# Stick-breaking attention: triangle and key sums from rounded high and low parts

**Profiler page.** How to read it: one execution, slowest core, us unless ns; L and a number is a source line. 1 busy time by engine, 2 the same in 40 slices (tenths; PEclk the granted TensorE clock), 3 DMA queues, 4 the chain that set the end, 5 groups by cost and what they waited for, 6 DMA issues and landing times.

```text
span 3979.5 us, 52983 instructions
## 1 busy us (share of the span) xinstructions
PE 3847.7 (97%) x21476; PEld 2921.4 (73%) x21476; DVE 2649.8 (67%) x3280; ACT 1914.6 (48%) x2724; POOL 580.9 (15%) x656
## 2 busy tenths in 40 slices
PE   7999999999999999999999879999999999999999
PEld 5776567787776567787763467888888888888887
DVE  3336876677236777644245582889889868898898
ACT  4326765423326775523336543544535655445454
POOL 0001111101001111201028861000000340000010
PEclk9999999999999999999999989999999999999999
DMA  4110100143111100022100011211111101111111
GB/s 173 62 45 24 24 1 1 64 183 117 56 48 35 24 1 1 22 109 71 56 32 1 4 43 43 74 53 64 53 43 65 63 32 53 64 53 50 67 54 64
DMA packets 56148, 208.31 MB, mean 52 GB/s; under 512 B 14561, under 2 KB 15201, under 8 KB 43873
## 3 DMA queue, kind: packets, MB, share of 16 engines
q1 hardware_dynamic: 41648, 150.25, 10.9%
q10 hardware_dynamic: 14256, 54.67, 3.8%
HBM read 188.12 MB, written 12.58 MB: 50 GB/s over the span
## 4 chain that ended last, share of the span: by engine, by line
PE 83%; DVE 9%; ACT 3%; issue 3%; POOL 1%; DMA 1%; SPq 0%; ACTq 0%; DVEq 0%; POOLq 0%
PE ps L1593 30%; PE ps L933 15%; PE ps L1302 3%; PE ps L1157 3%; PE ps L1159 3%; PE ps L1158 3%; PE ps L1023 2%; PE ps L1258 2%; PE ps L1355 2%; PE ps L1243 2%; PE ps L1344 2%; PE ps L1273 1%; PE ps L1040 1%; PE ps L989 1%; PE ps L1398 1%
## 5 line engine op out<-in xcount | busy, mean ns | idle before, releaser
L1593 PE MATMUL ps<-x_piece1hi,w_piece1hi 128*128 128x512 f32 x672 | 262.4, 390 | 0.2 <-DVE x_piece1lo L3259 0.2
L1593 PE MATMUL ps<-x_piece0hi,w_piece0hi 128*128 128x512 f32 x672 | 262.3, 390 | 0.0
L1593 PE MATMUL ps<-x_piece0hi,w_piece0lo 128*128 128x512 f32 x672 | 261.5, 389 | 0.0
L1593 PE MATMUL ps<-x_piece1lo,w_piece1hi 128*128 128x512 f32 x672 | 261.5, 389 | 0.0
L1593 PE MATMUL ps<-x_piece1hi,w_piece1lo 128*128 128x512 f32 x672 | 261.4, 389 | 0.0
L1593 PE MATMUL ps<-x_piece0lo,w_piece0hi 128*128 128x512 f32 x672 | 261.4, 389 | 0.0
L1593 PE MATMUL ps<-x_piece2hi,w_piece2lo 128*128 128x512 f32 x672 | 261.4, 389 | 0.0
L1593 PE MATMUL ps<-x_piece2hi,w_piece2hi 128*128 128x512 f32 x672 | 261.4, 389 | 0.0
L1593 PE MATMUL ps<-x_piece2lo,w_piece2hi 128*128 128x512 f32 x672 | 261.4, 389 | 0.0
L933 PE MATMUL ps<-n_hi_m,w_lo 128*128 128x512 f32 x608 | 238.2, 392 | 0.0
L2678 DVE TENSOR_REDUCE small<-ps 128x1 f32<-128x1024 f32 x128 | 154.7, 1215 | 31.1 <-PE ps L1302 31.0
(11 more groups left out here) (459 smaller groups left out, 10382.1 us busy)
## 6 DMA issues: line engine op xcount, KB each, us to landing
w<-in_wstream SPq DMA_DIRECT2D x87, 1024.0 KB, 5.0
arena<-in_wstream SPq DMA_DIRECT2D x40, 1024.0 KB, 5.0
arena<-in_wstream ACTq DMA_DIRECT2D x16, 1024.0 KB, 5.4
out<-h ACTq DMA_DIRECT2D x32, 256.0 KB, 2.3
h<-in_na_bias ACTq DMA_DIRECT2D x6, 1152.0 KB, 5.2
h<-in_xT SPq DMA_DIRECT2D x2, 2048.0 KB, 12.3
m<-in_wstream SPq DMA_DIRECT2D x4, 1024.0 KB, 16.0
h<-in_xT ACTq DMA_DIRECT2D x4, 1024.0 KB, 11.9
```

The costliest lines, as they stand in the source:

```text
L1593: last = mm(dst[:, e, :], a_part[:, pair, k, f], b_part[:, k, :], start=(n in FRESH and half == 0 and k == 0 and t == 0), stop=(half == 1 ...
```

**Old kernel.**

| what | us |
| --- | --- |
| median of 3 runs (3977.74 to 3985.77) | 3979.51 |
| the profiled execution's own time | 3981.28 |
| its span | 3979.5 |
| busy in the span: TensorE, VectorE, ScalarE, GpSimd | 3847.7, 2649.8, 1914.6, 580.9 |
| busy from 2054 to 2266 us (four windows added): TensorE, VectorE, ScalarE, GpSimd | 200.5, 110.4, 129.9, 163.8 |
| granted clock in those four windows, as a share of 2.4 GHz | 0.97, 1.00, 1.00, 1.00 |
| chain, one unit from 2171.16 us: triangle, key sums, scores, values (4 passes each) | 1.98, 1.01, 1.06, 1.01 |
| gaps before VectorE's maximum, put down to ScalarE's logarithm | 61.4 |

**Computes.**

```python
def stick_breaking_attention(q, k, v):
    ...
    def one_block(args):
        qb, blk = args
        z = jnp.einsum('bhqd,bhkd->bhqk', qb, kf) * scale
        q_pos = blk * Q_BLOCK + jnp.arange(Q_BLOCK)
        causal = key_pos[None, :] < q_pos[:, None]
        log_beta = jax.nn.log_sigmoid(z)
        log_1m_beta = jnp.where(causal, jax.nn.log_sigmoid(-z), 0.0)
        tail = lax.cumsum(log_1m_beta, axis=3, reverse=True) - log_1m_beta
        w = jnp.where(causal, jnp.exp(log_beta + tail), 0.0)
        return jnp.einsum('bhqk,bhkd->bhqd', w.astype(v.dtype), v)
```

**Patch.** The softplus values are split into a high part (a copy rounded to fp32r, by ScalarE) and a low part (the rest, by VectorE), and the triangle and the ones are kept as fp32r. The triangle product and the key sums are made for both parts and added up in PSUM. For the key sums each call now writes all 128 rows: the ones stand in a row of zeros, ones, zeros, so that a slice of it puts the sum of one head in its half. TensorE's order is tails(u), values(u - 1), scores(u + 3), and ScalarE's and VectorE's orders take in the new steps. The three high parts lie in the two weight buffers, so that the load of one later weight block waits for the end of the stage.

```diff
--- before.py
+++ after.py
@@ -150,7 +150,8 @@
 
 LATER = {"product": ("first_sum", 16), "piece_hi": ("lay_sig", 32), "piece_lo": ("lay_gated", 32), "read_act": ("lay_rstd", 6),
          "read_dve": ("df_inverse", 64), "q_sum": ("lay_added", 28), "t_form": ("lay_free", 64), "unit_linear": ("low_done", 48),
-         "unit_done": ("log_done", 48), "n_made": ("lat_hi", 2 * 24), "t_ln": ("lat_lo", 2 * 24), "ple_hi": ("t_hi", 12), "ple_lo": ("t_split", 12)}
+         "unit_done": ("log_done", 48), "n_made": ("lat_hi", 2 * 24), "t_ln": ("lat_lo", 2 * 24), "ple_hi": ("t_hi", 12), "ple_lo": ("t_split", 12), "sp_hi": ("lat_main", 48),
+         "sp_lo": ("lat_ss", 48)}
 LATER.update({f"q_in{i}": (f"ada_first{i}", 32) for i in range(4)})
 
 
@@ -453,6 +454,7 @@
 LAYER_STREAMED = LAYER1_BLOCKS - ADA_BLOCKS
 LATENT_FREED_AT = {LAYER_STREAMED * layer + LAYER_STREAMED - GATE_BLOCKS - OUT_BLOCKS + b: (MLA_H // 2) * (2 * layer + 1) + 2 + b
                    for layer in range(L) for b in range(2)}
+BREAK_FREED_AT = L * LAYER_STREAMED + 8
 DIFFERENTIAL_AT = {LAYER_STREAMED * layer + LAYER_STREAMED - GATE_BLOCKS - OUT_BLOCKS: layer for layer in range(L)}
 
 
@@ -668,11 +670,14 @@
         s5_half, at = region(arena, at, S5_G * S5_GH)
         assert at <= sb_end
         sb_mask, at = region(arena, sb_end, 2, P)
-        sb_tri, at = region(arena, at, P)
+        sb_tri, at = rounded_at("sb_tri", "arena", ARENA, at, P), at + P
         s5_bb, at = region(arena, at, 2, S5_G * S5_GH)
         s5_pow, at = region(arena, at, 2, S5_G * (Q5 + 1))
         s5_turn, at = region(arena, at, 256)
+        sb_ones, at = rounded_at("sb_ones", "arena", ARENA, at, 192), at + 192
         assert at <= ARENA, at
+        sb_lo = rounded_at("sb_lo", "arena", ARENA, sb_at, 3, 2, HALF)
+        sb_hi = [rounded_at(f"sb_hi{i}", f"w{i // 2}", BLK, i % 2 * S, 2, HALF) for i in range(3)]
         s5_c, _ = region(rope_cos, 0, 2, S5_G * S5_GH)
         s5_vec, _ = region(rope_sin, 0, 24, S5_G)
 
@@ -813,6 +818,8 @@
                     sp.wait_ge(sems["acc_ready"], 8 * (j - 1))
                 if j in LATENT_FREED_AT:
                     sp.wait_ge(sems["lat_rs"], LATENT_FREED_AT[j])
+                if j == BREAK_FREED_AT:
+                    sp.wait_ge(sems["av_done"], SB_U)
                 sp.dma_start(w[j % 2][:, :], a["wstream"][STREAMED[j]]).then_inc(sems[f"w_loaded{j % 2}"], 16)
 
             def differential_loads(layer):
@@ -1393,17 +1400,20 @@
                 def tails(u):
                     hp, hf, kt, q0, _ = SB_UNITS[u]
                     width = (hf + 1) * HALF - q0
-                    pe.wait_ge(sems["sp_done"], T.since("sp_done", u + 1))
+                    pe.wait_ge(*on("sp_lo", u + 1))
+                    parts = (sb_hi[u % 3], sb_lo[:, u % 3, :, :])
                     for j in range(2):
-                        last = mm(ps[:, 2 * (u % 3) + j, 0:width], sb_tri, sb_l[:, u % 3, j, 0:width],
-                                  start=False, stop=True, skip_group_check=True)
+                        for x in parts:
+                            last = mm(ps[:, 2 * (u % 3) + j, 0:width], sb_tri[:, :], x[:, j, 0:width],
+                                      start=False, stop=True, skip_group_check=True)
                     last.then_inc(sems["tri_done"], 1)
                     if kt:
                         if SB_LATER[u]:
                             pe.wait_ge(sems["e_done"], T.since("e_done", SB_LATER[u]))
-                        for j in range(2):
-                            last = mm(ps[64 * j:64 * j + 64, 7, 0:width], ones[:, 0:64], sb_l[:, u % 3, j, 0:width],
-                                      start=True, stop=True, skip_group_check=True)
+                        for part, x in enumerate(parts):
+                            for j in range(2):
+                                last = mm(ps[:, 7, 0:width], sb_ones[:, 64 - 64 * j:192 - 64 * j], x[:, j, 0:width],
+                                          start=(part == 0 and j == 0), stop=(part == 1 and j == 1))
                         last.then_inc(sems["tail_done"], 1)
 
                 def values_of(u):
@@ -1418,15 +1428,15 @@
                                   start=True, stop=True, skip_group_check=True)
                     last.then_inc(sems["av_done"], 1)
 
-                scores(0)
-                scores(1)
+                for u in range(3):
+                    scores(u)
                 for u in range(SB_U + 1):
                     if u < SB_U:
                         tails(u)
-                    if u + 2 < SB_U:
-                        scores(u + 2)
                     if u:
                         values_of(u - 1)
+                    if u + 3 < SB_U:
+                        scores(u + 3)
             phase_end()
 
 
@@ -2146,7 +2156,7 @@
                 for i in range(2, EVEN_COUNTS.n + 1):
                     step(i)
             phase_end()
-            with T.span(low_done=SB_U, log_done=SB_U, tri_done=SB_U, tail_done=SB_LATER[-1], w_done=SB_U,
+            with T.span(low_done=SB_U, log_done=SB_U, sp_done=SB_U, tri_done=SB_U, tail_done=SB_LATER[-1], w_done=SB_U,
                         e_done=SB_LATER[-1], av_done=SB_U, scaled_done=SB_LATER[-1]):
                 def softplus_log(u):
                     hp, hf, kt, q0, _ = SB_UNITS[u]
@@ -2156,12 +2166,18 @@
                     act.wait_ge(sems["a_link"], T.next("a_link"))
                     nc.scalar.activation(x, x, ACT.Ln, bias=1.0).then_inc(sems["log_done"], 1)
 
+                def softplus_high(u):
+                    hp, hf, kt, q0, _ = SB_UNITS[u]
+                    width = (hf + 1) * HALF - q0
+                    act.wait_ge(sems["sp_done"], T.since("sp_done", u + 1))
+                    nc.scalar.activation(sb_hi[u % 3][:, :, 0:width], sb_l[:, u % 3, :, 0:width], ACT.Copy).then_inc(sems["sp_hi"], 1)
+
                 softplus_log(0)
+                softplus_high(0)
+                softplus_log(1)
                 for u in range(SB_U):
                     hp, hf, kt, q0, _ = SB_UNITS[u]
                     width = (hf + 1) * HALF - q0
-                    if u + 1 < SB_U:
-                        softplus_log(u + 1)
                     act.wait_ge(sems["tri_done"], T.since("tri_done", u + 1))
                     if u >= 2:
                         act.wait_ge(sems["av_done"], T.since("av_done", u - 1))
@@ -2174,6 +2190,10 @@
                             act.wait_ge(sems["scaled_done"], T.since("scaled_done", e - 1))
                         nc.scalar.activation(sb_e[:, e % 2, 0:width], ps[:, 7, 0:width], ACT.Exp, scale=-1.0)\
                             .then_inc(sems["e_done"], 1)
+                    if u + 1 < SB_U:
+                        softplus_high(u + 1)
+                    if u + 2 < SB_U:
+                        softplus_log(u + 2)
             phase_end()
             act.dma_start(s5_d, a["s5_d"]).then_inc(sems["d_loaded"], 16)
             nc.scalar.preload_act_table_set("sigmoid_and_others")
@@ -3007,8 +3027,10 @@
                     group_out(i, C.groups[i])
                 block_rest(w_hi_m)
             dve.wait_ge(sems["sb_masks"], T.next("sb_masks", 16))
-            V.scalar_tensor_tensor(out=sb_tri, in0=sb_mask[:, 0, :], scalar=-1.0, in1=ident, op0=ALU.mult,
+            V.scalar_tensor_tensor(out=sb_tri[:, :], in0=sb_mask[:, 0, :], scalar=-1.0, in1=ident, op0=ALU.mult,
                                    op1=ALU.subtract)
+            for i in range(3):
+                V.tensor_scalar(sb_ones[:, 64 * i:64 * i + 64], ones[:, 0:64], float(i == 1), None, ALU.mult)
             dve.wait_ge(sems["loads"], T.next("loads", 16 * 4))
 
             def v5(i):
@@ -3128,6 +3150,13 @@
                     dve.wait_ge(sems["log_done"], T.since("log_done", u + 1))
                     V.tensor_tensor(out=x, in0=ps[:, 2 * (u % 3):2 * (u % 3) + 2, 0:width], in1=x, op=ALU.max).then_inc(sems["sp_done"], 1)
 
+                def softplus_low(u):
+                    hp, hf, kt, q0, _ = SB_UNITS[u]
+                    width = (hf + 1) * HALF - q0
+                    dve.wait_ge(*on("sp_hi", u + 1))
+                    V.tensor_tensor(out=sb_lo[:, u % 3, :, 0:width], in0=sb_l[:, u % 3, :, 0:width],
+                                    in1=sb_hi[u % 3][:, :, 0:width].bitcast(F32), op=ALU.subtract).then_inc(sems["sp_lo"], 1)
+
                 def add_values(u):
                     hp, hf, kt, q0, _ = SB_UNITS[u]
                     o = m[:, 4 + hp, q0:(hf + 1) * HALF]
@@ -3142,11 +3171,14 @@
                 bounded(0)
                 softplus(0)
                 bounded(1)
+                softplus_low(0)
                 for u in range(SB_U + 1):
                     if u + 1 < SB_U:
                         softplus(u + 1)
                     if u + 2 < SB_U:
                         bounded(u + 2)
+                    if u + 1 < SB_U:
+                        softplus_low(u + 1)
                     if u:
                         add_values(u - 1)
```

**Predicted.** TensorE's work, in places the VectorE-ScalarE exchange, bounded the 212 us stage; 33 us saved would nearly all become waiting in a new ring: 210 us plus 2 us filling. Hence 3978 us, range 3963 to 3994.

**After the run.** Run time stayed within half a per cent, up by 0.37%.

| | median us | lowest to highest | ratio to before, 95% interval |
| --- | --- | --- | --- |
| before | 3980.2 (7 runs) | 3977.74 to 3985.77 | |
| after | 3993.79 (7 runs) | 3990.53 to 3999.55 | 1.0037 [1.0026, 1.0048] |

The account below looks back on a forecast made before the run.

Parts of the forecast that it names:

- The subtraction takes 1.23 us.: Stick-breaking stage, VectorE between softplus and triangle: the added subtraction was priced at 1.23 us at full width.
- the ring: Stick-breaking stage: copy 1.05, subtraction 1.23, triangle 1.07, exponentials 1.01 and 0.59, about 5.0 us for a full unit.
- TensorE sets the pace of the kernel before, by its work.: Stick-breaking stage, about 212 us: TensorE, busy 200.5 us, sets most of the pace; VectorE-ScalarE exchange sets some full-width stretches.
- a way to be faster than forecast: Stage: reordering hides copy and subtraction behind other units better than thought, up to 3950 us open; faster given 0.31.
- The saved 33 us become waiting in a new ring of copy, subtraction, triangle and two exponentials: Stage: triangle saves 0.9 us for each of 36 full-width equivalents, 33 us; nearly all becomes waiting in the ring.
- the walk through the widths: Stage: twelve widths of a head pair through both rings, about 52.5 us, 210 us for four, against 212 before.
- 2 us of filling: Stage: filling the longer pipeline costs 2 us once.
- the exchange: Stage: two-way VectorE (minimum, maximum) and ScalarE (exponential, logarithm) exchange sets the pace in some full-width stretches; TensorE waits 12 us.
- The strongest way to slower: Stage: in-order waits of three engines miss each other by 0.3 us in each of 48 units, 3993 us; slower given 0.27.

**Why the prediction was wrong, and what was right.**

The forecast was 3978 us, that is no change; the kernel takes 3993.8 us instead of 3980.2, at the very edge of the range (3963 to 3994). The main cause is a collision between VectorE and GpSimd: the new subtraction (softplus minus its high part) reads two operands in SBUF, each such instruction and GpSimd's instructions wait for one another, and the slowed GpSimd sets the pace of the stage. With that one operation reading PSUM instead, same width, place and waits (the low part zero), the kernel took 3978.1 us, ratio 1.000 [0.999, 1.0009] to before, and its stage, from VectorE's first minimum to the last product with the values, 215.4 us instead of 234.3.

- *"The subtraction takes 1.23 us."* This term was mis-sized. The figure was read from an operation of the same form in a stage where GpSimd did nothing. Here it took 1.45 us at full width, and 58.2 us in sum over 48 units, against 46.0 us for the operation from PSUM. This lengthens the ring too: with all of GpSimd's pieces of the tables moved behind the stage, the stage took 222.0 us, 6.6 more than with the operation from PSUM, and triangle, subtraction and copy led its chain of waits. A lower granted clock of TensorE (0.93 against 0.98) may have a share in these 6.6 us.
- *GpSimd left out of the sum.* This was the step that failed most. The prediction counted rings through TensorE, VectorE and ScalarE and passed over the engine that was busy for 163.8 of 212 us with pieces of a later stage's tables. Its busy time in the stage rose from 171.6 us without the collisions to 201.3 us with them, about 30 us for 48 subtractions. It waits 14.5 to 16.5 us before its first scaling, so this wait, its own 171 us and the 0.07 us between some 270 operations already fill about 205 us (201.7 us of stage in the run with the low part left out, where its operations made up more than four fifths of the chain between 2100 and 2250 us). 30 us more put it on the chain of waits of the kernel after, where it made up all of the middle of the stage. When 58 of its 218 pieces were moved behind the stage, the stage shrank by 9.4 us with the subtractions as long as ever. Moving all 218 behind it shortened it by 12.3 us, and in the kernel before by 2.6 us.
- *"TensorE sets the pace of the kernel before, by its work."* Half right. TensorE was busy for 200.5 of 212 us, but part of the pace was its order. The new order put alone into the kernel before gave 3966.1 us, 0.9962 [0.9947, 0.9977]. VectorE had waited 35.8 us there for scores and masks that stood behind other products in TensorE's queue. The prediction gave the order no term in its sum and named it only as a way to be faster than forecast.
- *"The saved 33 us become waiting in a new ring of copy, subtraction, triangle and two exponentials"* (a ring: steps on several engines of which each waits for the one before, and the first for the last of an earlier unit). The mechanism was right, the 33 us were too many: TensorE's busy time for the triangle fell from 76.0 to 51.2 us, by 25. Without the collisions the stage took 215.4 us, where the walk through the widths gave 52.5 us for a head pair, 210 in all, plus 2 us of filling. By the starts of VectorE's minimum its second and third head pairs took 51.9 us each, and triangle (15%), low part (14%) and copy (13%) led its chain. The steps of the exchange between VectorE and ScalarE had another 31% of it. With the low part left out altogether (no subtraction, two passes instead of four) the kernel took 3959.3 us. So the 3978 us of the run without collisions match the forecast because the ring was priced well; the kernel as it stands adds the collisions, for which the sum had no term.
- *The strongest way to slower was given as in-order waits of three engines that miss each other by 0.3 us a unit, 3993 us.* The time came out there by luck: the loss came by another way, through a fourth engine, GpSimd, whose instructions and the subtraction wait for each other.

Put together by the measured totals: the order alone brings 3979 to 3966 us, high and low parts without collisions bring that to 3978, and the subtraction's operands in SBUF bring it to 3994. The middle step compares two kernels that each ran against before, so it is known only to about 7 us.

**What to carry to other kernels.**

Before putting an operation with two SBUF tensors on VectorE, look at what GpSimd does in the same stretch: if it is busy for most of it, price the operation as a stop for both, and give GpSimd's busy time, its first wait and the gaps between its operations a line of their own among the candidates for the pace. A duration is worth as much as the neighbours it was measured with, so take it from a stretch where the same engines run. When a change brings a new order and new arithmetic together, price and try them apart: here the order alone was the part that won, and TensorE's saved passes could win little behind it, since the stage was then within 2 us of what GpSimd's work allows (202.8 against 201.7 us).

**What the runs showed that I had not expected.**

The collision costs GpSimd more than VectorE: some 30 us for GpSimd and 12 us for VectorE over 48 subtractions. VectorE's instruction is held for the rest of one short GpSimd operation (0.61 or 0.73 us; the longest subtraction took 1.76 us instead of 1.23), GpSimd's for nearly the whole of a long subtraction (1.70 us instead of 0.61).

Fewer GpSimd pieces don't mean fewer collisions. With all of them behind the stage, the subtractions of 384 columns for two heads still took 1.40 us instead of 0.96, as they fell on the scalings.

TensorE's granted clock fell where it waited. The kernel after, over four stretches of the stage (length, busy time of TensorE, weight loads, VectorE, ScalarE, GpSimd, then TensorE's granted clock, DMA share and GB/s):

```profile
2054.00:2110.00 56.00, 43.45 (x201) 24.18 (x201) 41.07 (x46) 40.85 (x57) 35.48 (x60) 0.91 0.00 0
2110.00:2160.00 50.00, 39.06 (x194) 21.24 (x192) 37.96 (x44) 38.58 (x54) 46.15 (x59) 1.00 0.00 1
2160.00:2210.00 50.00, 39.94 (x190) 21.81 (x188) 39.08 (x44) 36.58 (x50) 46.20 (x57) 0.97 0.00 0
2210.00:2266.00 56.00, 44.92 (x209) 23.90 (x208) 38.82 (x46) 40.75 (x58) 51.88 (x63) 0.92 0.00 1
```

Before it was 0.97, 1.00, 1.00 and 1.00. In the timeline the first triangle after a wait of 4.54 us has its passes 0.42 to 0.59 us apart instead of 0.23, which is the lower of the two levels, 1.2 GHz. With the low part from PSUM the clock was 0.94, 1.00, 1.00 and 1.00. It doesn't take a collision to lower it: with the low part left out, TensorE was busy for 150 of the 196 us from 2054 to 2250, and the clock was 0.91, 0.86, 0.97 and 0.89 in that kernel, the fastest of all. What the clock cost the kernel after was not measured apart. From 2100 to 2260 us its chain of waits holds GpSimd alone, so the clock is a candidate only for the two ends of the stage. Half of the passes of triangle and key sums multiply zeros in the run with the low part from PSUM, and whether that bears on the clock no run shows.
